# Down projection of three of four SwiGLU parts by seven half-size products per pair of output tiles

**Profile.** One profiled execution on the slowest core, in us unless ns is written; L12 is line 12 of the kernel. 1 busy time (PEld: TensorE's weight loads), 2 busy tenths in 40 slices (PEclk: granted clock), 3 DMA queues, 4 the chain that ended last, 5 costly groups with the idle time before them and its releaser, 6 DMA issues.

```text
span 1670.2 us, 31644 instructions
## 1 busy us (share of the span) xinstructions
PE 1642.1 (98%) x12244; PEld 1593.3 (95%) x12244; DVE 1107.0 (66%) x2058; ACT 804.8 (48%) x1506; POOL 578.5 (35%) x436
## 2 busy tenths in 40 slices
PE   9999999999999999999999999999999999999998
PEld 8999999999998999999999999899989999999998
DVE  5666655565655896587477689543458965874766
ACT  4465555454655654255144445544356541552443
POOL 4453446454553032022012347664550320220122
PEclk9999999999999999999999999999999999999999
DMA  6221223243323133233223222443241332332231
GB/s 189 79 60 55 62 77 97 72 104 104 86 63 80 52 101 111 67 101 103 76 78 100 74 80 69 107 110 100 63 117 52 101 102 68 98 110 80 77 93 67
DMA packets 282744, 145.45 MB, mean 87 GB/s; under 512 B 60334, under 2 KB 273004, under 8 KB 282596
## 3 DMA queue, kind: packets, MB, share of 16 engines
q1 hardware_dynamic: 278136, 136.27, 29.5%
q0 software_dynamic: 3616, 6.92, 1.5%
q10 hardware_dynamic: 844, 0.24, 0.1%
HBM read 130.69 MB, written 15.32 MB: 87 GB/s over the span
## 4 chain that ended last, share of the span: by engine, by line
PE 81%; DVE 10%; ACT 3%; issue 3%; DMA 1%; POOL 1%; SPq 0%; DVEq 0%; ACTq 0%
PE ACC L1286 39%; PE ACC L1705 7%; PE ACC L1707 7%; PE ACC L1706 7%; PE T L1286 3%; PE S L1286 3%; PE ACC L1566 2%; PE S L1541 2%; DVE SCO L2924 2%; DVE TOP L2921 1%; ACT PR L2148 1%; PE S L1707 1%; PE S L1705 1%; PE S L1706 1%; PE T L1554 1%
## 5 line engine op out<-in xcount | busy, mean ns | idle before, releaser
L3600 POOL TENSOR_TENSOR HF<-SG,U 128x576 f32<-128x576 f32 x44 | 65.0, 1477 | 501.0 <-ACT SG L2336 402.5
L1286 PE MATMUL ACC<-XGh,WH 128*128 128x288 f32 (+1 forms) x1008 | 227.9, 308 | 6.2 <-ACT U L2401 2.1
L3434 POOL TENSOR_TENSOR WL<-RAW,WH 128x1024 fp32r<-128x1024 f32 (+3 forms) x84 | 181.3, 2161 | 143.6 <-ACT WH L2023 143.3
L1286 PE MATMUL ACC<-XGh,WL 128*128 128x288 f32 (+1 forms) x1008 | 215.4, 295 | 0.0
L1286 PE MATMUL ACC<-XGl,WH 128*128 128x288 f32 (+1 forms) x1008 | 215.4, 295 | 0.0
L2023 ACT ACTIVATE WH<-RAW 128x1024 fp32r<-128x1024 f32 (+3 forms) x159 | 153.1, 971 | 81.0 <-PE ACC L1286 43.4
L1705 PE MATMUL ACC<-TB,WH 128*128 128x288 f32 x640 | 189.1, 295 | 0.6
L1707 PE MATMUL ACC<-TB,WL 128*128 128x288 f32 x640 | 188.7, 295 | 0.0
L1706 PE MATMUL ACC<-TB,WH 128*128 128x288 f32 x640 | 188.5, 295 | 0.0
L1286 PEld LDWEIGHTS ACC<-XGh,WH 128*128 128x128 f32 (+1 forms) x1008 | 159.2, 188 | 11.5 <-ACT U L2401 2.6
L1286 PE MATMUL ACC<-HH,WH 128*128 128x288 f32 x960 | 166.5, 295 | 0.0
(11 more groups left out here) (473 smaller groups left out, 4400.1 us busy)
## 6 DMA issues: line engine op xcount, KB each, us to landing
RAW<-in_w_gate_dram SPq DMA_DIRECT2D x44, 512.0 KB, 3.8
RAW<-in_w_up_dram SPq DMA_DIRECT2D x44, 512.0 KB, 4.6
RAW<-in_w_down_dram SPq DMA_DIRECT2D x32, 512.0 KB, 4.2
RAW<-in_w_in_even_dram SPq DMA_DIRECT2D x29, 512.0 KB, 4.9
RAW<-in_w_in_odd_dram SPq DMA_DIRECT2D x28, 512.0 KB, 4.4
RAW<-in_w_out_even_dram SPq DMA_DIRECT2D x16, 512.0 KB, 4.4
RAW<-in_w_down_dram SPq DMA_DIRECT2D x16, 384.0 KB, 3.5
RAW<-in_w_out_odd_dram SPq DMA_DIRECT2D x8, 512.0 KB, 5.1
```

What stands on the lines that cost most here:

```text
L1286: ins = pe.matmul(out[0:m, 512 * b:512 * b + width], left, right[:, b * width:(b + 1) * width], start=(first and part == 0), stop=(last an ...
L3434: pool.tensor_tensor(WL[slot][:, 0:n], RAW[slot][:, 0:n], WH[slot][:, 0:n].bitcast(F32), ALU.subtract).then_inc(w_lo_pool, 1)
L3600: pool.tensor_tensor(HF[:, q, :], SG[:, q, :], U[:, q, :], ALU.mult).then_inc(h_out, 1)
```

**Old kernel.**

| | before |
|---|---|
| median of 3 runs | 1670.27 us (1669.53 to 1674.03) |
| span of the profiled execution | 1670.2 us |
| mean granted TensorE clock | 0.998 |
| PE busy | 1642.1 us (98%), 12244 matmuls |
| VectorE busy | 1107.0 us (66%), 2058 instructions |
| ScalarE busy | 804.8 us (48%), 1506 instructions |
| Pool busy | 578.5 us (35%), 436 instructions |

**Computes.**

```python
D_FF = 2816                                    # 22 tiles of 128
def _swiglu(h, w_gate, w_up, w_down):
    return (jax.nn.silu(h @ w_gate) * (h @ w_up)) @ w_down
for layer in range(2):
    x = x + mixer(_rmsnorm(x, g_attn[layer]))
    x = x + _swiglu(_rmsnorm(x, g_ffn[layer]), w_gate[layer], w_up[layer], w_down[layer])
y = _rmsnorm(x, g_final)
```

**Patch.** The parts become 4, 6, 6 and 6 tiles. Of all but the last part, the down projection is made for two output tiles at a time as a block product of halves of the part's hidden tiles (2 or 3) by halves of the tokens, with the same seven products; these down pairs stand in one sequence of cycles with the gate pairs, each group of four behind the first gate pair of the next part. For the right-hand factors Pool makes sums of the token halves of the hidden tiles (T1, T2 and T3, T4) and splits them with ScalarE. Of a pair's two results VectorE scales and adds the even tile to x, Pool the odd one. The last part keeps its plain `down`. The core of the diff, with the changes of names and indices left out:

```diff
-PARTS = (8, 8, 6)
+PARTS = (4, 6, 6, 6)
+def ffn_pairs():
+    seq = []
+    for p, n in enumerate(PARTS):
+        seq += [("gate", PART_STARTS[p] + c) for c in range(1 if p else PLAIN, n)]
+        if p < LAST_PART:
+            seq.append(("gate", PART_STARTS[p + 1]))
+            seq += [("down", p, c) for c in range(DT // 2)]
+    return seq
+def opens_down(j):
+    return not is_gate(j) and FFN_PAIRS[j][2] == 0
+def block_width(j):
+    return BLOCK if is_gate(j) else half_of(FFN_PAIRS[j][1]) * P
 # loads
+                else:
+                    _, part, c = FFN_PAIRS[j]
+                    n = PARTS[part]
+                    sources = [tiles(a["w_down"][layer], PART_STARTS[part] * P, n, m * P, P) for m in (2 * c, 2 * c + 1)]
 # TensorE
-                for k in range(4):
+                for k in range(count):          # 4 for a gate pair, half the part's tiles for a down pair
+                    if not is_gate(j):
+                        xh, xl = {"P1": (HH[:, k, 0, FIRST], HH[:, k, 1, FIRST]),
+                                  "P5": (HH[:, k, 0, SECOND], HH[:, k, 1, SECOND]),
+                                  "P2": (HH[:, KEPT + k, 0, FIRST], HH[:, KEPT + k, 1, FIRST]),
+                                  "P3": (HH[:, KEPT + k, 0, SECOND], HH[:, KEPT + k, 1, SECOND]),
+                                  "P6": (T23[:, k, 0, FIRST], T23[:, k, 1, FIRST]),
+                                  "P7": (T23[:, k, 0, SECOND], T23[:, k, 1, SECOND]),
+                                  "P4": (T4[:, k, 0, :], T4[:, k, 1, :])}[what]
                     pe.matmul(out, hi[:, w], xh, ...)
                     pe.matmul(out, hi[:, w], xl, ...)
                     ins = pe.matmul(out, lo[:, w], xh, ...)
+            def cycle(layer, j):
+                ...
+                seven_product("P1", layer, j)
+                if j:
+                    sum_done_product(layer, j - 1)          # P4
+                if opens_down(j):
+                    fifth_product(layer, j)
+                    last_product(layer, j - 1)              # P3
+                    second_product(layer, j)
+                    sixth_product(layer, j)
+                else:
+                    second_product(layer, j)
+                    if j:
+                        last_product(layer, j - 1)          # P3
+                    sixth_product(layer, j)
+                    fifth_product(layer, j)
+                pe.wait_ge(s7_lo, seven_lo.made("S3", layer, j))
+                pe.wait_ge(copy_done, copies.made("t2", layer, j))
+                seven_product("P7", layer, j)
-                for part, n in enumerate(PARTS):
-                    for c in range(first_pair(part), n):
-                        cycle(layer, part, c)
-                    down(layer, part)
+                for j in range(NPAIRS):
+                    cycle(layer, j)
+                down(layer, LAST_PART)
 # ScalarE: high parts of the hidden tiles' sums
+            def sums_hi(layer, f):
+                ...
+                act.activation(T23[:, i, 0, FIRST], kept_t1(i), ACT.Copy)
+                act.activation(T23[:, i, 0, SECOND], kept_b12(i), ACT.Copy).then_inc(ht_hi, 1)
 # VectorE
                 if before:
                     add_up("c12", layer, j - 1)
+                    if is_gate(j - 1):
+                        add_up("gr", layer, j - 1)
+                    else:
+                        add_even_down(layer, j - 1)
+                if late:                                    # opens_down(j)
+                    add_up("c11", layer, j)
+            def add_even_down(layer, j):
+                _, part, c = FFN_PAIRS[j]
+                m, t = 2 * c, G[:, j % 2, :]
+                dve.wait_ge(sum_made, sums.made("c12", layer, j))
+                link(dve.tensor_tensor(t, t, RSTD[:, :], ALU.mult))
+                ...
+                dve.tensor_tensor(X[:, m, :], t, X[:, m, :], ALU.add).then_inc(x_even, 1)
 # Pool
+            def hidden_product(layer, f):
+                ...
+                    pool.tensor_tensor(first, g[:, FIRST], u[:, FIRST], ALU.mult)
+                    pool.tensor_tensor(kept_b12(pos), g[:, SECOND], u[:, SECOND], ALU.mult).then_inc(h_out, 1)
+                ...
+                if kind == "first":
+                    pool.tensor_tensor(kept_t1(pos), kept_b12(pos), first, ALU.subtract).then_inc(h_sum, 1)
+                else:
+                    ...
+                    pool.tensor_tensor(kept_t1(i), u[:, SECOND], kept_t1(i), ALU.subtract).then_inc(h_sum, 1)
+                    pool.tensor_tensor(kept_b12(i), u[:, SECOND], kept_b12(i), ALU.subtract).then_inc(h_sum, 1)
+            def add_down(layer, j):
+                _, part, c = FFN_PAIRS[j]
+                m, t = 2 * c + 1, U[:, j % 2, :]
+                ...
+                pool.tensor_tensor(t, t, RSTD[:, :], ALU.mult).then_inc(x_scaled, 1)
+                ...
+                pool.tensor_tensor(X[:, m, :], t, X[:, m, :], ALU.add).then_inc(x_pool, 1)
```

More of the change, by code:

```diff
@@ L231, in share_first, with part_of, half_of, is_gate @@
     return (h, s) in ((0, 0), (0, 5), (16, 3))
+LAST_PART = len(PARTS) - 1
+PART_STARTS = tuple(sum(PARTS[:p]) for p in range(len(PARTS)))
+KEPT = 3
+def part_of(f):
+    p = max(i for i, first in enumerate(PART_STARTS) if first <= f)
+    return p, f - PART_STARTS[p]
+def half_of(part):
+    return PARTS[part] // 2
+def ffn_pairs():
[6 more added lines that the diff above has]
+    return seq
+FFN_PAIRS = ffn_pairs()
+NPAIRS = len(FFN_PAIRS)
+GATE_AT = {pair[1]: j for j, pair in enumerate(FFN_PAIRS) if pair[0] == "gate"}
+DOWN_AT = {pair[1:]: j for j, pair in enumerate(FFN_PAIRS) if pair[0] == "down"}
+def is_gate(j):
+    return FFN_PAIRS[j][0] == "gate"
+def opens_down(j):
+    return not is_gate(j) and FFN_PAIRS[j][2] == 0
+def block_width(j):
+    return BLOCK if is_gate(j) else half_of(FFN_PAIRS[j][1]) * P
+def deferred(f):
+    p, pos = part_of(f)
+    return p > 0 and pos == 0
+def tile_split_in(j):
+    if j >= 6 and is_gate(j - 6) and deferred(FFN_PAIRS[j - 6][1]):
+        return FFN_PAIRS[j - 6][1]
+    if 2 <= j < NPAIRS + 2 and is_gate(j - 2) and not deferred(FFN_PAIRS[j - 2][1]):
+        return FFN_PAIRS[j - 2][1]
+    return None
+def token_halves(f):
+    p, pos = part_of(f)
+    if p == LAST_PART:
+        return "plain"
+    return "first" if pos < half_of(p) else "second"
+def hidden_at(f):
+    p, pos = part_of(f)
+    return pos if p == LAST_PART or pos < half_of(p) else KEPT + pos - half_of(p)
 def build(nc, a, outs, scratch):
@@ L383, in plan_tail @@
         plan_burst(h - 1)
[L387 to L411, removed]
+    prods, copies, sums, mixes, seven_hi, seven_lo, hsums, hsplits, xsums = (Order() for _ in range(9))
@@ new lines, in plan_pairs, with add @@
+    def plan_pairs(layer):
+        def add(order, what, j):
+            order.add(what, layer, j)
+        for f in range(FT):
+            p, pos = part_of(f)
+            if token_halves(f) == "first":
+                hsums.add("T1", layer, p, pos)
+            if token_halves(f) == "second":
+                i = pos - half_of(p)
+                for what in ("T2", "T3", "T4"):
+                    hsums.add(what, layer, p, i)
+                for what in ("T23", "T4"):
+                    hsplits.add(what, layer, p, i)
+        for p in range(LAST_PART):
+            for m in range(DT):
+                xsums.add(layer, p, m)
+        for what in ("WG", "S12"):
+            add(seven_hi, what, 0)
+        add(seven_lo, "WG", 0)
+        add(mixes, "S1", 0)
+        add(mixes, "S2", 0)
+        add(seven_lo, "S12", 0)
+        add(seven_hi, "S3", 0)
+        add(mixes, "S3", 0)
+        add(seven_lo, "S3", 0)
+        for j in range(NPAIRS + 1):
+            this, before = j < NPAIRS, j > 0
+            late = this and opens_down(j)
@@ L412, in plan_pairs @@
             if this:
-                add(prods, "P1", c)
+                add(prods, "P1", j)
             if before:
-                add(prods, "P4", c - 1)
-            if this:
-                add(prods, "P2", c)
-            if before:
[L419 to L425, removed]
+                add(prods, "P4", j - 1)
+            if late:
+                add(prods, "P5", j)
+                add(prods, "P3", j - 1)
+                add(prods, "P2", j)
+                add(prods, "P6", j)
+                add(prods, "P7", j)
+            else:
+                if this:
+                    add(prods, "P2", j)
+                if before:
+                    add(prods, "P3", j - 1)
+                if this:
+                    for p in ("P6", "P5", "P7"):
+                        add(prods, p, j)
@@ L426, in plan_pairs @@
+            if before:
+                add(copies, "t3", j - 1)
             if this:
                 if before:
[L428 to L431, removed]
+                    add(seven_hi, "S12", j)
+                    add(seven_hi, "S3", j)
+                add(copies, "t1", j)
             if before:
```

(226 more changed lines are left out.)

558 lines of the change are left out of this document (289 added, 269 removed).

**Forecast.** It took VectorE to limit the down cycles, TensorE the rest: 1670.3 us before, plus 3 for VectorE's extra time, minus 12 absorbed by its lead, plus 2 for group openings, made 1663 us, range 1650 to 1679.

**Effect.** New time over old: 1.0085, so slower.

The changed kernel took 1684.19 us (median of 4 runs, 1683.40 to 1685.09), the kernel before 1669.90 us: a ratio of 1.0085 with a 95% interval of 1.0073 to 1.0097, 14.3 us slower. The profiled execution took 1685.09 us, with a span of 1683.3 us.

The account below looks back on a forecast made before the run.

Parts of the forecast that it names:

- TensorE set the pace before: Gate cycles and plain down of the kernel before: TensorE busy 45.00 of 45 us and 174.86 of 175, 0.132 us per matmul.
- 192 matmuls fall away: Down pairs: 63 matmuls for 72 in parts of six, 42 for 48 in the part of four; 25.4 us saved.
- VectorE is the limit in the down cycles: Down cycles: VectorE needs 9.16 us against 8.3 of matmuls (parts of six), 7.46 against 5.5 (part of four).
- a lead of VectorE at the entry of each group: Six groups of down cycles: VectorE enters about 2 us ahead of TensorE, regained in gate cycles; some 12 us absorbed.
- VectorE's excess: All down pairs: VectorE needs 206 us where plain down took 203; 3 us lost if nothing is absorbed.
- the openings of the groups, where product P7 follows P6 directly: Start of each group of down cycles: P7 waits for a copy after P6, in all about 2 us.
- The way to 1680 us: Down cycles: serial chain of block sums, high and low parts adds 0.7 us each, 17 us over 24; slower, chance 0.17.

**Why the prediction was wrong.**

The main cause of the measured 14.3 us more: the change saved 25 us of matmuls and paid 27.9 us for two things, Pool's additions to x that hold up VectorE in the down cycles (18.3 us when they were cut to 32 of 576 columns, 1684.19 to 1665.93), and a late split of the first hidden tile of each layer (9.1 us when it was moved one place forward, to 1675.06). With both taken away, the odd tiles' additions thus being left out but for 32 columns, the kernel took 1656.32 us. It is still 11.7 us above the 1644.6 us (1670.0 - 25.4) that the matmuls alone would have given. In its trace TensorE's waits in the seven products come to 9.5 us, against 0.5 us before: 3.9 for low parts of weights that VectorE makes, 3.3 at the openings of the groups of down pairs, 2.3 for low parts of the right-hand factors. The remaining 2 to 3 us were not taken apart; the slow clock has no part in them, as the mean granted clock was 0.999 (0.998 before).

- That TensorE set the pace before, at 0.132 us per matmul: right. That 192 matmuls fall away, 25.4 us: right in count (12244 to 12052 weight loads) and in price, as the gate cycles still run at 0.133 us.
- That VectorE is the limit in the down cycles by its own work, with 7.46 us a cycle in the part of four (hidden tiles) and 9.16 us in the parts of six: this step failed, and a price was missing in it. The trace has 7.82 and about 8.95 us, by estimate 8 x 7.82 + 16 x 8.95 = 206 us over 24 pairs, just as forecast, but by luck. When Pool's additions were cut to 32 columns, with VectorE's work unchanged, the cycles took 6.61 and 8.35 us. In the part of four VectorE's own work is still above the 5.6 us of its matmuls. In the parts of six, 8.35 us is the time of 63 matmuls: VectorE was the limit there only by what Pool held it up. The prediction took the odd tiles' additions off VectorE and charged nothing for handing them to Pool, which cost 18.3 us; errors of the other sign hid this in the sum.
- The luck, in a cycle of the part of four. Too much was charged for S1, VectorE's sum of two weight blocks, 0.72 us where 0.42 was measured; and durations were added up as if they stood end to end, while 14 operations with 8.40 us of durations fit into a cycle of 7.82 us, as most start before the one before has ended (0.58 us). Too little was charged for the multiplication by RSTD, 0.758 us where 1.49 was measured beside Pool's addition, and for the low part of one block, 0.41 us where 0.90 was measured. 7.46 - 0.30 - 0.58 + 0.73 + 0.49 = 7.80 us. The hold-up could be seen in the trace of the kernel before: S1 on 512 columns, priced at its mean of 1.44 us, took 0.69 us where Pool was idle and up to 1.73 us where Pool was multiplying.
- That a lead of VectorE at the entry of each group absorbs 12 us: too much. With the first tiles split earlier the kernel was still 4.7 us slower than the one before beside it (1675.06 against 1670.39), where 3 - 12 + 2 would make it 7 us faster. A rough estimate: 3 us of VectorE's excess, 4 us of openings and 3 us of slow clock, less 4.7, leave 5 to 6 us absorbed.
- That the openings of the groups, where product P7 follows P6 directly and waits for a copy, cost 2 us: too little. The six waits between P6 and P7 stand in TensorE's waits as 3.3 us of "issue", and the matmuls start 0.84 us instead of 0.13 us apart there, which makes 6 x 0.7 = 4.3 us.
- The sum, 1670.3 + 3 - 12 + 2 = 1663 us, has no term for the gate cycles at the start of a layer: this failed outright, by 9.1 us, the largest single piece of the 21 us by which the sum fell short. The change was read for its down cycles; that dropping the buffer HF ties a place in U to the split of its tile was in the full diff and was not followed to its waiter.
- The way to 1680 us that the prediction named, a longer serial chain of block sums, high and low parts, was not what happened: VectorE's queue in the down cycles has hardly any idle time, so it was busy or held up by Pool, not waiting for a chain.

What Pool does to VectorE agrees with the Trainium skill, "SBUF — State Buffer", section "Who interferes with whom": "A DVE instruction with two SBUF inputs contends with a GpSimd instruction that reads SBUF, not with one that only writes it". The trace shows it in the multiplication that ended 0.63 us behind Pool's addition, and, with VectorE's scaling and addition cut to 32 columns, in a multiplication of 32 columns that still took 0.92 us, while sums with one operand in PSUM kept 0.45 us. The same page of the Trainium skill, section "SBUF: two separate sides", calls this an exclusive lock held for a whole instruction and no division of bandwidth. The operation of 32 columns bears that out here: it ended 0.05 us behind Pool's addition.

That sharing was worth something shows in the kernel in which VectorE did all of these additions: 1697.61 us, 13.4 us more. In a cycle of the part of four Pool took 1.5 us of work from VectorE and gave 1.2 us back as waiting (6.61 us without Pool's additions, 7.82 us with them), so that the cycle fell only from 8.07 to 7.82 us. In the parts of six, where TensorE's 8.35 us is the floor, it fell from 9.62 to about 8.95 us.

**What to carry to other kernels.**

Before work is handed from VectorE to Pool, look which of VectorE's operations have all their operands in SBUF and run at that moment: they pay for Pool's operation with their own time, and a mean duration in the profile may already hold such waits. Where fewer matmuls are bought with more element-wise work, compare TensorE's and VectorE's time cycle by cycle; a share of 66% over the whole span said nothing of cycles where VectorE took 7.8 us and TensorE's matmuls 5.6. When a buffer is dropped and a product made in place, follow the semaphore that now frees the place to the first cycle that waits for it.

**What the hardware showed beyond the question.**

The stretch behind the late split in the changed kernel (first fence), the like one of the kernel with the earlier split (second fence), and that of the kernel whose VectorE additions were cut to 32 columns, with the late split (third fence); the third number from the end is the granted clock.

```profile
593.00:600.00 7.00, 4.59 (x23) 4.36 (x23) 4.78 (x8) 3.69 (x8) 1.54 (x2) 0.76 0.10 31
```

```profile
585.00:600.00 15.00, 14.27 (x109) 14.07 (x108) 14.59 (x20) 8.04 (x17) 9.71 (x8) 1.00 0.36 106
```

```profile
585.00:605.00 20.00, 16.87 (x126) 16.45 (x125) 16.32 (x21) 10.06 (x20) 8.88 (x8) 1.00 0.27 79
```

- In the part of four, TensorE had been held up in each cycle, and last for 1.83 us; when it went on at 647.39 us its granted clock was the lower of its two levels, 1.2 GHz for 2.4, and the 4 us from 647 to 651 have a mean of 0.58. Matmuls then started 0.24 us apart instead of 0.13. The 2.4 us of waiting for the late split were followed by the same (0.76 over 593 to 600 us), and with the split earlier the stretch around it had a granted clock of 1.00. So a wait can cost more than its own length, but it need not: in the third kernel the same wait of 2.4 us stood at the same place, and the granted clock stayed at 1.00. What decides between the two no run here shows.
- A matmul of 288 columns has a duration of 0.29 us in the profile where such matmuls start every 0.13 us. Busy time over count gives the price of one; its duration does not.
